# More places for scaled chunks in the norms, and half of two stages' modulations on another engine

**Profiler page.** One profiled execution on the slowest core, in us unless ns is written; L12 is line 12 of the kernel. 1 busy time (PEld: TensorE's weight loads), 2 busy tenths in 40 slices (PEclk: granted clock), 3 DMA queues, 4 the chain that ended last, 5 costly groups with the idle time before them and its releaser, 6 DMA issues.

```text
span 1634.6 us, 25410 instructions; the slowest of 8 cores (1628.0 to 1634.6 us)
## 1 busy us (share of the span) xinstructions
PE 1486.7 (91%) x8548; PEld 698.3 (43%) x8548; DVE 952.2 (58%) x1678; ACT 493.1 (30%) x739; POOL 158.3 (10%) x235
## 2 busy tenths in 40 slices
PE   1679999999999995698888998999999999999998
PEld 1224555455554442243444444444344444444443
DVE  2256666566666664464556564455376666666666
ACT  1552111111111126755646566144421111111110
POOL 2141000000000012300000000021210000000000
PEclk9889999999999997799999899999999999999999
DMA  9916233444223332357125265474222222222105
GB/s 172 241 31 95 38 67 54 76 78 78 50 55 65 66 91 103 93 126 160 32 59 140 88 152 128 112 181 78 52 40 37 36 37 37 38 38 39 27 1 206
DMA packets 35787, 134.69 MB, mean 82 GB/s; under 512 B 5072, under 2 KB 5200, under 8 KB 33616
## 3 DMA queue, kind: packets, MB, share of 16 engines
q0 software_dynamic: 22560, 79.88, 28.1%
q1 hardware_dynamic: 13104, 53.18, 9.4%
HBM read 191.95 MB, written 20.97 MB: 130 GB/s over the span
## 4 chain that ended last, share of the span: by engine, by line
PE 81%; DMA 5%; ACT 5%; DVE 4%; issue 4%; POOL 1%; DVEq 0%; ACTq 0%; POOLq 0%; SPq 0%
PE ps L838 48%; PE ps L898 18%; DMA arena<-wts 4%; PE ps L1087 3%; PE ps L1076 3%; PE ps L930 2%; PE ps L875 2%; ACT arena L1131 1%; PE ps L1022 1%; PE ps L1045 1%; DMA arena<-xin 1%; DVE arena L1312 1%; DVE arena L1249 1%; POOL arena L1544 1%; DMA arena<-ebias 1%
## 5 line engine op out<-in xcount | busy, mean ns | idle before, releaser
L838 PE MATMUL ps<-arena 128*128 128x512 bf16 (+1 forms) x4096 | 928.2, 375 | 27.7 <-DMA arena<-wts 9.8
L838 PEld LDWEIGHTS ps<-arena 128*128 128x128 bf16 x4096 | 397.3, 99 | 470.5 <-issue 63.6
L1312 DVE SCALAR_TENSOR_TENSOR arena<-ps,arena 128x512 f32<-128x512 f32 (+1 forms) x792 | 515.7, 712 | 7.6 <-PE ps L898 7.1
L898 PE MATMUL ps<-arena 128*128 128x512 bf16 (+1 forms) x1584 | 364.4, 371 | 30.3 <-DVE arena L1312 17.6
L1142 ACT ACTIVATE arena<-ps 128x512 f32<-128x512 f32 (+1 forms) x198 | 113.5, 574 | 814.0 <-PE ps L838 813.9
L1304 DVE TENSOR_TENSOR arena<-arena,ps 128x512 bf16<-128x512 f32 (+1 forms) x198 | 130.1, 657 | 376.8 <-PE ps L838 353.6
L898 PEld LDWEIGHTS ps<-arena 128*128 128x128 bf16 x1584 | 153.6, 98 | 208.1 <-issue 60.0
L1529 POOL DMA_DIRECT2D arena<-wts x150 | 80.1, 540 | 1200.4 <-PE ps L838 880.0
L1131 ACT ACTIVATE arena<-arena 128x512 bf16<-128x512 f32 (+1 forms) x108 | 80.4, 777 | 43.4 <-DVE arena L1249 23.0
L1249 DVE TENSOR_TENSOR arena<-arena 128x512 f32<-128x512 f32 (+1 forms) x92 | 60.8, 682 | 50.6 <-ACT arena L1122 34.8
L1207 ACT ACTIVATE arena<-ps 128x1024 bf16<-128x1024 f32 (+2 forms) x96 | 76.6, 830 | 20.6 <-PE ps L1022 20.5
(11 more groups left out here) (88 smaller groups left out, 685.3 us busy)
## 6 DMA issues: line engine op xcount, KB each, us to landing
arena<-wts POOLq DMA_DIRECT2D x150, 512.0 KB, 7.5
arena<-xin SPq DMA_DIRECT2D x8, 1024.0 KB, 13.7
xspill<-arena SPq DMA_DIRECT2D x4, 2048.0 KB, 6.3
arena<-xspill SPq DMA_DIRECT2D x4, 2048.0 KB, 14.0
yoT<-arena SPq DMA_DIRECT2D x32, 256.0 KB, 2.2
arena<-ebias SPq DMA_DIRECT2D x12, 640.0 KB, 5.6
arena<-ebias SPq DMA_DIRECT2D x8, 768.0 KB, 4.9
nkT<-arena SPq DMA_DIRECT2D x8, 256.0 KB, 3.6
```

Source lines behind the costliest of these rows:

```text
L838: mm = e.matmul(bank_ap(b)[:, 0:n], lhsT=w[:, kc, cs], rhs=xnview(kc, t), start=kc == 0, stop=kc == 7)
L898: mm = e.matmul(bank_ap(bk)[:, 0:n], lhsT=w[:, jj, m * 128:(m + 1) * 128], rhs=HB[:, HB_TURN[which, b, t] % 2, jj, 0:n], start=jj == 0, st ...
L1312: e.scalar_tensor_tensor(out=xview(m, t), in0=bank_ap(BANK["dn", which, b, t, m])[:, 0:n], scalar=DER[:, 6 * which + 2, m, cond:cond + 1], ...
```

**Old kernel.**

| what | value |
|---|---|
| time, median of 3 runs | 1636.43 us |
| time of the profiled execution | 1636.12 us |
| its span, slowest of 8 cores | 1634.6 us |
| PE (TensorE) busy | 1486.7 us, 91% |
| DVE (VectorE) busy | 952.2 us, 58% |
| ACT (ScalarE) busy | 493.1 us, 30% |
| POOL (GpSimd) busy | 158.3 us, 10% |
| chain that ended last | PE 81%, DMA 5%, ACT 5%, DVE 4%, issue 4%, POOL 1% |

**Reference program.**

```python
def rms_norm(x, g):
    xf = x.astype(jnp.float32)
    y = xf * lax.rsqrt(jnp.mean(xf * xf, axis=-1, keepdims=True) + EPS)
    return (y * g.astype(jnp.float32)).astype(x.dtype)

def modulate(h, shift, scale):
    return h * (1.0 + scale) + shift

def swiglu(h, w_gu, w_dn):
    a, u = jnp.split(h @ w_gu, 2, axis=-1)
    return (jax.nn.silu(a) * u) @ w_dn

h = modulate(rms_norm(x, lp['g_ff1']), sh1, sc1)
x = x + 0.5 * g1 * swiglu(h, lp['w_ff1_in'], lp['w_ff1_out'])
h = modulate(rms_norm(x, lp['g_mix']), sh2, sc2)
proj = h @ lp['w_in']
...   # pool mixer, attention, gates and a projection give the change of x
h = modulate(rms_norm(x, lp['g_ff2']), sh3, sc3)
x = x + 0.5 * g3 * swiglu(h, lp['w_ff2_in'], lp['w_ff2_out'])
```

**Change tried.** The norms of the first stage get 8 places each, in the memory that norm 0 used, and all others 6 places, in memory that the mixer uses between the second and the third norms. In norms 2 to 9 the modulations of chunks 1, 3, 5 and 7 go to VectorE. A scaled chunk waits for the modulation that last read its place, and the copies of values for the context tokens on ScalarE, which share that memory, wait for norm 9.

```diff
-    def __init__(self, i, stage, tile, sq, sc, mo, bufs=2):
+
+    def __init__(self, i, stage, tile, sq, sc, mo, bufs):
...
-NORMS = [Norm(0, 0, 0, "va", "v", "av", bufs=8), Norm(1, 0, 1, "a", "v", "a")]
-NORMS += [Norm(t, 0, t, "pppppppa", "vvvp", "a") for t in (2, 3, 4)]
-NORMS += [Norm(5 + t, 1, t, "pa", "vvvp", "a") for t in range(5)]
-NORMS += [Norm(10 + t, 2, t, "pa", "v" if t < 2 else "vvvp", "a") for t in range(4)]
+NORMS = [Norm(0, 0, 0, "va", "v", "av", 8), Norm(1, 0, 1, "a", "v", "a", 8)]
+NORMS += [Norm(t, 0, t, "pppppppa", "vvvp", "av", 8) for t in (2, 3, 4)]
+NORMS += [Norm(5 + t, 1, t, "pa", "vvvp", "av", 6) for t in range(5)]
+NORMS += [Norm(10 + t, 2, t, "pa", "v" if t < 2 else "vvvp", "a", 6) for t in range(4)]
...
-        TB = {2: mem(oTB, 4096, F32, "p (s t) -> p s t", s=2), 8: mem(oG, 16384, F32, "p (s t) -> p s t", s=8)}
+        TB = {6: mem(oG + 16384, 12288, F32, "p (s t) -> p s t", s=6), 8: mem(oG, 16384, F32, "p (s t) -> p s t", s=8)}
...
         def scale_ready(q, i, c):
 
-            if NORMS[i].bufs == 2 and c >= 2:
-                q.wait_ge(*MOD_AT[i, c - 2])
-            elif NORMS[i].bufs == 2 and i >= 2:
-                q.wait_ge(*MOD_AT[i - 1, c + 6])
+            nb = NORMS[i].bufs
+            if c >= nb:
+                q.wait_ge(*MOD_AT[i, c - nb])
+            elif i >= 1 and NORMS[i - 1].stage == NORMS[i].stage:
+                q.wait_ge(*MOD_AT[i - 1, c + (7 - c) // nb * nb])
             q.wait_ge(sig["rstd"], i + 1)
...
             def v(half, i):
                 if half == 1:
                     return
+                normed(q, norm_of(1, 4))
                 q.wait_ge(sig["vb"], i - 3)
                 q.wait_ge(st_nv[i % 4], 16 * (i // 4))
                 q.wait_ge(sig["v"], i + 1)
```

**After the run.** New time over old: 1.0095, so slower.

The changed kernel took 1652.36 us (median) against 1636.31 us: slower, with a ratio of 1.0095 (95% interval 1.008 to 1.011), so within 2%. Its profiled execution took 1653.1 us, with a span of 1651.5 us.

What follows compares the result with a forecast made beforehand. The prediction took TensorE to bound the kernel nearly everywhere, at 91% of the span. Gains of 10 us in second norms, 3 us in first and 3 us in last gave 1636 - 16 = 1620 us, between 1608 and 1632 us 8 times in 10.

Steps and rivals of the forecast that it cites:

- first norms: Forecast term: TensorE waited 4.2 us there for modulations, and 3 us of it was taken as gain.
- second norms: Forecast term: five norms, each about 2 us earlier on ScalarE, give 10 us of TensorE's 30.2 us of waits.
- that lockstep: With two places a scaled chunk needs the modulation two chunks back; GpSimd idled 2.76 us, ScalarE's last modulation waited 0.80 us.
- own chain as unchanged: VectorE takes on 2.2 us of modulations per norm and gives back about as much in waits for places.
- the waits that VectorE loses: VectorE's waits for places, expected to shrink by about the 2.2 us per norm that its four added modulations take.
- the relief of ScalarE: Four of eight modulations per norm, 0.81 us each, leave ScalarE; its last modulation and following Silu or square come 2 us earlier.
- Last norms: Forecast term: two run beside a TensorE that never waits, the third left it waiting 3.01 us; 3 us gain taken.
- the Silu that the forecast read it from: ScalarE's Silu in the last norms, where TensorE had waited 3.01 us; source of the 3 us gain.
- The prediction's way to a slower kernel: If VectorE does not get its waits back: 2.2 us more for each of eight norms, 17 us; over 2% slower, chance 0.03.

**Why the prediction was wrong.**

The forecast was 1620 us, 16 us faster; the kernel took 1652.36 us against 1636.31 us, 16 us slower.

**The main cause.** More places let GpSimd finish its two scalings of a norm early, and it went on to the squares of the next tile while VectorE was still scaling and modulating. VectorE's operations that read and write SBUF then took half as long again or twice as long: in the first norms the mean scaling went from 712 to 1042 ns, the mean modulation from 543 to 1061 ns. The norm's part on VectorE grew from 6.2 to 13.1 us in the third norm, and TensorE, whose banks VectorE empties in program order, waited 11.2 us there in place of 4.3 us. In the second norms the mean scaling went from 763 to 1127 ns, and TensorE's wait for accumulations on VectorE from 20.7 to 28.9 us. With GpSimd's squares alone held back until the norm before is done, and nothing else altered, the changed kernel took 1628.73 us: 23.6 us less, and faster than the kernel before (ratio 0.9951). With GpSimd's squares and scalings cut to 8 columns in both kernels, the rest left out of the computation, the same change gained 7.9 us (1623.16 to 1615.25 us).

**The step that failed.** The prediction counted "GpSimd runs as soon as the norm's factor is there, and that lockstep goes" as a gain only, gave VectorE's operations the durations that they had beside an idle GpSimd, and took VectorE's "own chain as unchanged"; in the third norm it doubled, 13.1 in place of 6.2 us. The lockstep had been worth something: with two places GpSimd's last scaling could not begin before VectorE was nearly done, and so the squares, 7.02 us of GpSimd's time in the third norm, fell behind VectorE's part. The warning stood in the old trace: a scaling of VectorE beside one of GpSimd's took 0.91 us in the third norm and 1.21 us in the sixth, not 0.69 us.

The Trainium skill says so too: in "SBUF — State Buffer", section "Who interferes with whom", a VectorE instruction with two SBUF inputs contends with a GpSimd instruction that reads SBUF, one in a two-port mode contends as well, and one with at most one SBUF input outside those modes does not. The traces agree: scaling 712 to 1042 ns, modulation 543 to 1061 ns, and the accumulation with one operand in PSUM 712 to 713 ns over the whole kernel, with four in 2.73 us beside GpSimd's scaling and squares. In which mode the modulation ran no run here shows directly; with GpSimd cut, twice the columns (512 for 256) cost it 133 ns more (411 to 544 ns) and the scaling 265 ns more (421 to 686 ns), so it took its columns at twice the scaling's rate.

**VectorE's own time.** The prediction held that the waits that VectorE loses pay for four modulations of 0.54 us a norm. Without GpSimd's work beside it the change does gain, but 7.9 us, half of the 16 us: 6.6 us in the second norms and nothing in the first. With the squares held back, the kernel whose modulations all stay on ScalarE took 1626.22 us, the one with half of them moved 1628.73 us. Behind the small difference stand two larger ones: the move made the second norms 5.7 us shorter than in the kernel before, in place of 2.5 us, and the first norms 3.6 us longer, in place of 0.9 us shorter. So the gain of the whole comes from the places; the move pays in the second norms and loses it again in the first. Moving the modulations of the second norms alone was not tried.

**The terms, by stretch.** First norms: -3 us forecast, +12.5 us measured. The wait that was named there did shrink: TensorE waited 1.8 us for modulations in place of 4.2 us. But its idle time before down products grew from 11.8 to 22.8 us. Second norms: -10 us forecast, +7.2 us measured. TensorE's wait there for squares on ScalarE hardly changed (9.5 to 9.1 us), so that even the relief of ScalarE did not arrive: it waited for VectorE's scaling instead, 3.25 us before its last modulation in the sixth norm. Last norms, whose modulations all stay on ScalarE: -3 us forecast, -2.9 us measured. That agreement is partly luck: at the Silu that the forecast read it from, TensorE's wait fell by 0.8 us only (3.01 to 2.19 us), and all its waits in the last norms by 1.7 us (6.9 to 5.2 us); where the rest came from is not shown.

**The way to the other side.** The prediction's way to a slower kernel gave 1654 us, near the 1652 us measured, but by another mechanism: 2.2 us more on VectorE in each of eight norms at 0.54 us a modulation. The moved modulations alone, with two places, took 1642.83 us, 6.2 us more than the 1636.58 us of the kernel before in the same comparison, and not 17 us. The places alone, with no modulation moved, took 1640.61 us, 4.0 us more, where the prediction saw a gain. Together they cost 16 us, more than the sum of about 10 us; that a longer part of VectorE meets more of the squares would explain the rest, but was not tried by itself.

What stays open: the 6.2 us that the modulations cost when they were moved alone are explained from the trace only. Nearly all of it lay in the first norms (6.8 us, and 0.7 us in the second), where VectorE stands still for the two chunks that GpSimd scales, and its last modulation meets a square.

**What to carry to other kernels.**

More buffers let every engine run ahead, the ones that disturb too: ask what the freed engine does next in its program, and beside whom it does it. Where GpSimd and VectorE both work between places in SBUF, price VectorE's operations as if GpSimd were busy, and look in the trace for one instance in which the two overlap. Judge such a move stage by stage: here it paid in one and cost in another. If early work is not needed early, one wait that holds it back can turn a loss into a gain: 23.6 us here.

**What the runs showed of the hardware.**

VectorE and GpSimd mostly took turns, so that operations of 0.54 to 0.69 us took 1.07 to 1.52 us: in the third norm of the changed kernel seven operations of VectorE and seven squares of GpSimd filled the same 9.4 us. But VectorE could also lose its turn several times over. The timeline of the changed kernel in its eighth norm:

```profile
673.26 1.13 POOL L1532 DMA_DIRECT2D arena<-wts  x2
673.78 3.94 DVE L1262 TENSOR_SCALAR arena<-arena 128x512 bf16<-128x512 f32 x1
...
674.39 3.04 POOL L1539 TENSOR_TENSOR arena<-arena 128x512 bf16<-128x512 f32 x3
```

One modulation of 0.54 us took 3.94 us: it began while GpSimd was issuing two loads of weights (L1532), and ended 0.29 us after three squares in a row, which kept their undisturbed 1.01 us each. The record counts the time of being held up as busy time, so a busy share does not show it, only the mean of a group does.
